# Six gate chunks of a hybrid decoder layer formed from seven half-size block products

**Trace summary.** How to read it: one execution, slowest core, us unless ns; L and a number is a source line. 1 busy time by engine, 2 the same in 40 slices (tenths; PEclk the granted TensorE clock), 3 DMA queues, 4 the chain that set the end, 5 groups by cost and what they waited for, 6 DMA issues and landing times.

```text
span 605.7 us, 12195 instructions
## 1 busy us (share of the span) xinstructions
PE 595.6 (98%) x4987; PEld 554.3 (92%) x4987; DVE 315.4 (52%) x656; ACT 281.0 (46%) x575; POOL 97.2 (16%) x182
## 2 busy tenths in 40 slices
PE   8999999999999999999999999999999999999996
PEld 7999999888989999999988877799999999998675
DVE  4953113787414884575545547557544444345232
ACT  6964343576446422433654546473623423322143
POOL 2000100000013224656642332000000000010000
PEclk9999999999999999999999999999999999999999
DMA  8545542220235765777455624023532532260012
GB/s 292 167 125 194 170 157 91 70 71 2 70 123 185 253 196 183 233 221 240 135 197 170 201 91 149 30 71 105 169 110 70 162 118 70 83 212 23 0 38 104
DMA packets 58442, 81.02 MB, mean 134 GB/s; under 512 B 4602, under 2 KB 48178, under 8 KB 58131
## 3 DMA queue, kind: packets, MB, share of 16 engines
q1 hardware_dynamic: 49394, 54.28, 27.6%
q0 software_dynamic: 8848, 25.71, 13.4%
q10 hardware_dynamic: 144, 0.26, 0.1%
HBM read 72.99 MB, written 7.24 MB: 132 GB/s over the span
## 4 chain that ended last, share of the span: by engine, by line
PE 91%; DVE 3%; ACT 2%; DMA 2%; issue 1%; SPq 0%; ACTq 0%
PE pj L781 21%; PE pj L782 20%; PE pj L783 20%; PE pt_bank L889 3%; PE ps L792 2%; PE ps L781 2%; PE po_bank L933 2%; PE ps L782 2%; PE ps L783 2%; PE ps L873 2%; PE po_bank L916 1%; PE ps L1157 1%; PE ps L1158 1%; PE ps L1156 1%; DMA w_raw<-in_w_mem_kv 1%; DMA region<-in_mem_prompt 1%
## 5 line engine op out<-in xcount | busy, mean ns | idle before, releaser
L781 PE MATMUL pj<-xh,w_hi 128*128 128x260 f32 x1024 | 294.1, 287 | 0.1
L782 PE MATMUL pj<-xh,w_lo 128*128 128x260 f32 x1024 | 289.2, 282 | 0.0
L783 PE MATMUL pj<-xl,w_hi 128*128 128x260 f32 x1024 | 289.0, 282 | 0.0
L781 PEld LDWEIGHTS pj<-xh,w_hi 128*128 128x128 f32 x1024 | 192.8, 188 | 5.4 <-issue 4.2
L782 PEld LDWEIGHTS pj<-xh,w_lo 128*128 128x128 f32 x1024 | 192.8, 188 | 0.2
L783 PEld LDWEIGHTS pj<-xl,w_hi 128*128 128x128 f32 x1024 | 192.9, 188 | 0.0
L1563 DVE TENSOR_TENSOR w_lo<-w_raw,w_hi 128x1024 fp32r<-128x1024 f32 x76 | 90.3, 1221 | 138.4 <-ACT w_hi L1204 138.4
L1204 ACT ACTIVATE w_hi<-w_raw 128x1024 fp32r<-128x1024 f32 x76 | 76.8, 1049 | 0.1
L1275 ACT ACTIVATE gate<-pj 128x260 f32<-128x260 f32 x44 | 17.0, 386 | 65.9 <-PE pj L783 65.9
L1275 ACT ACTIVATE region<-pj 128x260 f32<-128x260 f32 x28 | 10.8, 386 | 47.8 <-PE pj L783 47.8
L1332 ACT ACTIVATE work<-pt_bank 128x512 f32<-128x512 f32 (+3 forms) x40 | 21.3, 532 | 19.7 <-PE pt_bank L889 19.0
(11 more groups left out here) (377 smaller groups left out, 973.0 us busy)
## 6 DMA issues: line engine op xcount, KB each, us to landing
w_raw<-in_w_in SPq DMA_DIRECT2D x64, 512.0 KB, 4.4
ring<-in_cache_diff_kv POOLq DMA_DIRECT2D x24, 256.0 KB, 3.4
w_raw<-in_w_out SPq DMA_DIRECT2D x8, 512.0 KB, 4.7
ring<-in_cache_mem_kv POOLq DMA_DIRECT2D x12, 256.0 KB, 3.9
out<-stage SPq DMA_DIRECT2D x11, 256.0 KB
w_raw<-in_w_mem_kv SPq DMA_DIRECT2D x4, 512.0 KB, 7.7
region<-in_x_prompt SPq DMA_DIRECT2D x4, 512.0 KB, 10.1
out<-narrow SPq DMA_DIRECT2D x8, 256.0 KB
```

What stands on the lines that cost most here:

```text
L781: pe.matmul(out, wh, mh, start=(i == 0), stop=False)
L782: pe.matmul(out, wl, mh, start=False, stop=False)
L783: last = pe.matmul(out, wh, ml, start=False, stop=(i == n - 1))
```

**Starting point.**

| what | value |
|---|---|
| time, median of 3 | 607.61 us (606.82 to 607.87) |
| profiled execution, its own time | 607.34 us |
| its span in the profile | 605.7 us, 12195 instructions |
| TensorE matmul (PE) busy | 595.6 us, 98%, 4987 matmuls |
| weight load (PEld) busy | 554.3 us, 92% |
| VectorE (DVE) busy | 315.4 us, 52% |
| ScalarE (ACT) busy | 281.0 us, 46% |
| granted TensorE clock, mean | 0.998 of full speed |

**Task.**

```python
h = rms_norm(x, g_norm) @ w_in
qa, ka, va, za, qkv_b, zb, qm, zm, gates = jnp.split(h, IN_SPLIT_POINTS, axis=-1)
...
p_a = (o_a.reshape(b, t, A_WIDTH) * jax.nn.silu(za)) @ w_proj_a
p_b = (o_b.reshape(b, t, B_WIDTH) * jax.nn.silu(zb)) @ w_proj_b
p_m = (o_m.reshape(b, t, M_WIDTH) * jax.nn.silu(zm)) @ w_proj_m
g = jax.nn.sigmoid(gates).reshape(b, t, N_BRANCH, D_MODEL)
mixed = g[:, :, 0] * p_a + g[:, :, 1] * p_b + g[:, :, 2] * p_m
return x + mixed @ w_out
```

**Patch.** Six of the eight gate chunks after chunk 21 (22, 26, 30, 23, 27, 31) are each seen as a 2x2 block matrix (two halves of the 256 output rows, two halves of the 1024 inputs) times 2x2 blocks of x (two halves of the inputs, two halves of the 520 columns). The product is formed from seven block products of 4 x 3 matmuls of 128x260 instead of eight (a variant of Strassen's scheme by Winograd). For each such chunk VectorE makes four sums of weight blocks (128x512 elements each), and adds seven times 128x260 elements from the product banks; ScalarE copies the first product and takes the sigmoid of both row halves afterwards. The four sums of x blocks are made once, during chunks 25 and 29, in nine VectorE operations of 128x4x260 and four splits. The split weights of this part lie in a ring of eight quarters (128x512), filled eight entries ahead, each split by one ScalarE and one VectorE operation. The seven products use five of the projection's banks and the two banks pj0 and pj1. The output weights are all split after the gates: chunk 0 in the last gate chunk, chunk 1 during the last mixing.

```diff
--- before.py
+++ after.py
...
-        early_out = [("out", m - 1)] if m in (1, 2) else []
-        third += [("in", j) for j in gates_of(m)[:-1]] + early_out + [("in", gates_of(m)[-1]), ("proj", m)]
-    return first, beside_a, second, beside_bm, third, [("out", 2), ("out", 3)]
+        third += [("in", j) for j in gates_of(m)] + [("proj", m)]
+    return first, beside_a, second, beside_bm, third, [("out", c) for c in range(4)]
+
+
+HALVED = (22, 26, 30, 23, 27, 31)
+PIECES = ("w11", "w12", "s2", "s3", "s1", "s4", "w22")
...
+    STRAS = [POS["in", j] for j in HALVED]
+    NQ = len(PIECES)
+
+    RING, E0 = [], {}
+    for n in range(N_THIRD, N_OUT):
+        E0[n] = len(RING)
+        RING += [(n, p) for p in (PIECES if n in STRAS else ((0, 0), (0, 1), (1, 0), (1, 1)))]
...
+    def ring_at(e):
+
+        return (1 + e // 4) % 2, 4 * (e % 2), 128 * (e % 4 // 2)
+
+    def w_at(n, kt, tile):
+
+        if n < N_THIRD:
+            return n % 2, kt, 128 * tile
+        slot, k0, c0 = ring_at(E0[n] + 2 * tile + kt // 4)
+        return slot, k0 + kt % 4, c0
+
...
+        PRODUCTS = [w[:, 0:HALF] for w in (*bank[0:5], pj[0], pj[1])]
...
+        def wait_raw_used(eng, m):
+
+            n, half = divmod(m, 2)
+            if n < N_THIRD + 2:
+                wait_low(eng, m)
+            elif n >= N_OUT:
+                eng.wait_ge(s_lo, out_made(m))
+            elif n in STRAS and half == 0:
+                eng.wait_ge(s_ws, 4 * STRAS.index(n) + 3)
+                wait_made(eng, E0[n])
+            else:
+                wait_made(eng, E0[n] + (NQ - 1 if n in STRAS else 2 + half))
...
+            def block_product(out, e, high, low_, kx, part):
+
+                slot, k0, c0 = ring_at(e)
+                wait_made(pe, e)
+                for i in range(4):
+                    wh, wl = w_hi[:, slot, k0 + i, c0:c0 + 128], w_lo[:, slot, k0 + i, c0:c0 + 128]
+                    mh, ml = high[:, kx + i, part], low_[:, kx + i, part]
+                    pe.matmul(out, wh, mh, start=(i == 0), stop=False)
+                    pe.matmul(out, wl, mh, start=False, stop=False)
+                    last = pe.matmul(out, wh, ml, start=False, stop=(i == 3))
+                last.then_inc(s_q, 1)
+
+            def project_halved(n, m):
+
+                v = STRAS.index(n)
+                e = E0[n]
+                out = PRODUCTS
+                every = slice(0, HALF)
+
+                def sums(i):
+                    if v == 0:
+                        pe.wait_ge(s_xsl, X_ORDER.index(i) + 1)
+                    return XSUM[i]
+
+                def wait_added(k):
+                    if v:
+                        pe.wait_ge(s_u, NQ * (v - 1) + k)
+                pe.wait_ge(s_mx, 4 * m - 1)
+                pe.wait_ge(s_cp, v)
+                block_product(out[0], e, xh, xl, 0, first_half)
+                wait_added(1)
+                block_product(out[1], e + 1, xh, xl, 4, first_half)
+                wait_added(2)
+                block_product(out[2], e + 2, *sums(2), 0, every)
+                wait_added(3)
+                pe.wait_ge(s_mx, 4 * m)
+                block_product(out[3], e + 3, *sums(3), 0, every)
+                wait_added(5)
+                block_product(out[4], e + 4, *sums(1), 0, every)
+                wait_added(6)
+                pe.wait_ge(s_ev, U0[STRAS[0]])
+                block_product(out[5], e + 5, xh, xl, 4, second_half)
+                wait_added(7)
+                block_product(out[6], e + 6, *sums(4), 0, every)
+
             for m in range(4):
                 for j in gates_of(m):
+                    if POS["in", j] in STRAS:
+                        project_halved(POS["in", j], m)
+                        continue
                     for k in range(4):
                         project_unit(POS["in", j], k)
...
-                wait_low(pe, 2 * n + 1)
+                if m == 0:
+                    wait_low(pe, 2 * n + 1)
                 for tile in range(2):
                     for hf in range(2):
+                        if m and hf == 0:
+                            wait_made(pe, E0[n] + 2 * tile + 1)
                         i = 4 * m + 2 * tile + hf
...
                         else:
                             pe.wait_ge(s_ol, 2 + i)
                         for br, kts in enumerate(((0, 1, 2, 3), (4, 5), (6, 7))):
+                            if br == tile == 0 and n - 1 in STRAS:
+                                pe.wait_ge(s_u, NQ * STRAS.index(n - 1) + (5 if hf else 2))
                             last = product(bank[3 * (i % 2) + br][:, 0:HALF],
-                                           [(W_SLOT[n], kt, 128 * tile, 128, kt, a, b) for kt in kts], oh, ol)
+                                           [(*w_at(n, kt, tile), 128, kt, a, b) for kt in kts], oh, ol)
                         last.then_inc(s_pp, 1)
...
+            def hi_entry(e):
+
+                if e >= len(RING):
+                    return
+                n, p = RING[e]
+                wait_entry_used(act, e - 8)
+                if p in PIECES and p[0] == "s":
+                    act.wait_ge(s_ws, 4 * STRAS.index(n) + int(p[1]))
+                else:
+                    m = 2 * n + (int(p[2]) - 1 if p in PIECES else p[1])
+                    act.wait_ge(s_raw[m % 3], RAW_AT[m])
+                act.activation(entry(w_hi, e), entry_source(e), ACT.Copy).then_inc(s_hi, 1)
...
+            def gate_halved(n, m, mix_left):
+
+                v, br, e = STRAS.index(n), (SEQ[n][1] - 20) // 4, E0[n] + 8
+                act.wait_ge(s_q, NQ * v + 1)
+                if v:
+                    act.wait_ge(s_u, NQ * (v - 1) + 2)
+                act.activation(p_1, PRODUCTS[0], ACT.Copy).then_inc(s_cp, 1)
+                if mix_left is not None:
+                    mix_high(mix_left)
+                for i in range(6):
+                    hi_entry(e + i)
+                if n == STRAS[-1]:
+                    hi_split(N_OUT)
+                act.wait_ge(s_u, NQ * v + 6)
+                act.activation(gate[:, br, 0, :], gate[:, br, 0, :], ACT.Sigmoid).then_inc(s_ev, 2)
+                hi_entry(e + 6)
+                act.wait_ge(s_u, NQ * v + 7)
+                act.activation(gate[:, br, 1, :], gate[:, br, 1, :], ACT.Sigmoid).then_inc(s_ev, 2)
...
+            def weight_sums(e):
+
+                n, p = RING[e]
+                v = STRAS.index(n)
+                done = [ssum[:, v % 2, i, :, :] for i in range(4)]
+                w11, w21, w12, w22 = (raw_block(n, half, tile) for half in range(2) for tile in range(2))
+                if p == "s2":
+                    for half in range(2):
+                        m = 2 * n + half
+                        dve.wait_ge(s_raw[m % 3], RAW_AT[m])
+                    dve.tensor_tensor(done[0], w21, w22, ALU.add).then_inc(s_ws, 1)
+                    dve.wait_ge(s_ws, 4 * v + 1)
+                    dve.tensor_tensor(done[1], done[0], w11, ALU.subtract).then_inc(s_ws, 1)
+                elif p == "s3":
+                    dve.tensor_tensor(done[2], w11, w21, ALU.subtract).then_inc(s_ws, 1)
+                elif p == "s4":
+                    dve.wait_ge(s_ws, 4 * v + 2)
+                    dve.tensor_tensor(done[3], w12, done[1], ALU.subtract).then_inc(s_ws, 1)
+
+            def lo_entry(e):
+
+                if e + 1 < len(RING) and RING[e + 1][0] in STRAS:
+                    weight_sums(e + 1)
+                if e >= len(RING):
+                    return
+                dve.wait_ge(s_hi, made(e))
+                dve.tensor_tensor(entry(w_lo, e), entry_source(e), entry(w_hi, e).bitcast(f32),
+                                  ALU.subtract).then_inc(s_lo, 1)
...
+            def x_sum(i):
+
+                out = XRAW[i]
+                if i == 3:
+                    b12_h, b12_l = block(0, 1)
+                    b22_h, b22_l = block(1, 1)
+                    link(dve.tensor_tensor(out, b22_h, b12_h, ALU.subtract))
+                    link(dve.tensor_tensor(out, out, b22_l, ALU.add))
+                    dve.tensor_tensor(out, out, b12_l, ALU.subtract).then_inc(s_xs, 1)
+                elif i == 2:
+                    high, low_ = block(0, 0)
+                    dve.wait_ge(s_xs, 1)
+                    link(dve.tensor_tensor(out, XRAW[3], high, ALU.add))
+                    dve.tensor_tensor(out, out, low_, ALU.add).then_inc(s_xs, 1)
+                else:
+                    high, low_ = block(1, 1) if i == 1 else block(1, 0)
+                    dve.wait_ge(s_xs, 2)
+                    link(dve.tensor_tensor(out, high, XRAW[2], ALU.subtract))
+                    dve.tensor_tensor(out, out, low_, ALU.add).then_inc(s_xs, 1)
...
+            def lo_sum(i):
+
+                dve.wait_ge(s_xsh, X_ORDER.index(i) + 1)
+                dve.tensor_tensor(XSUM[i][1], XRAW[i], XSUM[i][0].bitcast(f32), ALU.subtract).then_inc(s_xsl, 1)
...
+            def add_halved(n):
+
```

(224 more changed lines are left out.)

47 lines of the change are left out of this document (31 added, 16 removed).

**Effect.** Change in run time: -0.91%.

The changed kernel takes 602.0 us (median of 4, 601.66 to 603.16) against 607.33 us before: a ratio of 0.9909 with a 95% interval of 0.9885 to 0.9933, so it is 5.3 us faster. The profiled execution is the slowest of the four, 603.16 us, with a span of 601.5 us. In it TensorE ran at a low granted clock for some 4 us near the start, long before the changed code, and its first branch projection starts 1.0 us later than before the change (410.31 us against 409.28).

A forecast was written before the change was run, and what follows sets the result against it. TensorE was taken as the bound, with VectorE becoming a second: 8.5 us saved, 5 us of it returning as waits, so 607.6 - 3.5 = 604.0 us, range 600.0 to 608.8 us; faster by over 0.2% with 0.68.

The forecast's parts named there:

- 72 x 118 ns = 8.5 us: In six gate chunks, 12 of 96 matmuls each are left out, saving 8.5 us of TensorE time, all on the path.
- VectorE becomes a second bound: From chunk 25 on, VectorE, in order and nearly full, limits too; single chunks run without stalls, projections tolerate some 3 us.
- what comes back: Of the 8.5 us saved, an estimated 5 us return as waits of TensorE for VectorE.
- VectorE's work from chunk 25 to the end of the last projection: About 124 us of VectorE against 116 us of TensorE; overlap of operations may bring it to 116 to 120 us.
- The output projection was to start late: After the last gate chunks, the last mixing also carries 2.4 us of output splits, so the output projection starts late.
- The other side: VectorE does not overlap operations; its 124 us chain and some 2 us of handoffs set the pace: about 609 us; slower, 0.16.

The follow-up runs named there:

- the ring alone: Against the kernel before: ring of quarters and late output splits, no halved chunks, first output split behind the last gate chunk; 609.94 us against 607.75.
- eight products: The changed kernel with the seventh block product of each of the six chunks formed twice; 611.03 us against 607.75 for the kernel before.
- the ring alone with the early split: Ring of quarters and late output splits, no halved chunks, first output split inside the last gate chunk; 607.61 us against 606.71 for the kernel before.

**Why the prediction was right, and where its sizes were off.**

**The main cause: 72 matmuls fewer on the engine that sets the pace.** The prediction took 72 x 118 ns = 8.5 us off TensorE, which was busy all the time there. Measured, the two stretches of three halved chunks (22, 26, 30 and 23, 27, 31) went from 34.36 to 30.27 and 30.28 us, 8.2 us together. It is the matmuls and not the rest of the change: with the seventh block product formed twice, so that each chunk has its 96 matmuls again with all of VectorE's new work, those stretches took 34.6 and 34.5 us and the kernel 611.0 us; with the ring of quarters and the late output splits but no halved chunk, and the first output split placed inside the last gate chunk, the kernel took 607.6 us against 606.7 before.

**That VectorE becomes a second bound, which shows at the projections and not in the chunks, was right.** TensorE stays busy in the halved chunks, and waits in the branch projections (projection m is that of round m), where the third of four units needs the banks that the first mixing frees, and for 0.2 us each at the first product behind projections 1 and 2. VectorE works in program order, and for the first 6.3 us of projection 1 it was still busy with sums and splits of x and of weights, so that TensorE stood for 1.6 us. Without the nine operations that form the sums of x projection 1 was back at its old 11.5 us, and the kernel took 599.9 us. With the weight sums reduced to 64 columns projection 2 went from 12.1 to 11.5 us and projection 1 from 13.7 to 12.5. The 0.6 us at projection 2 have a second candidate, which the prediction did not name: there VectorE stood for 1.2 us until a load of weights landed that the first of the next sums needs, and with the smaller sums that wait was gone as well. No run here separates the two.

**The step that was too large is what comes back: 5 us were forecast, 2.9 us were measured** (projection 1: 2.2, projection 2: 0.6, projection 0: 0.1), hence 602.0 us and not 604.0. The 5 us were an estimate and not a sum; it rested on two readings that were too dark.

- VectorE's work from chunk 25 to the end of the last projection was put at 116 to 120 us with overlap, 124 without. It was busy for 110.7 us. Its records there add up to 123.3 us, so the sum of lengths came out and the overlap was too small: 12.6 us instead of 4 to 8. Where an operation does not wait for the one before it, it starts 0.60 us after it although the record is 0.68 us long (128x512). Here the sum of the records' lengths overstates the chain by a tenth; the spacing in the timeline gives its price. That 124 and 123.3 agree so closely is partly chance: the forecast's rounds and chunks have four and seven quarter splits throughout, while the last chunk makes three and the last round none (some 5.5 us too much); on the other hand the output splits in that stretch take 4.9 us (four records of 1.22 us), of which the forecast named 2.4.
- The output projection was to start late because the last mixing also carries 2.4 us of output splits. It did not: it takes 51.90 us before and after, and nothing holds it up. The last round has none of the four quarter splits that the forecast gave to every round (4 x 0.69 = 2.8 us), so the output splits stand in their place and not on top; in projection 3 VectorE was busy for 9.4 of 11.5 us. The fear itself was sound: in the kernel without halved chunks that had this split behind the last gate chunk, TensorE stood for 1.4 us in the output projection, and the kernel took 609.9 us against 607.75 before.

**The other side** asked for VectorE to set the pace with operations that do not overlap and a chain of 124 us, for a time of about 609 us; they do overlap, and with 110.7 us of work in a stretch of 120.7 us that condition was not met.

**What to carry to other kernels.**

Leaving out matmuls on a saturated TensorE pays in full as long as the engine that makes up for them keeps up in each stage, not on average: here VectorE went from 29 to 36% to over 90% busy without a stall of TensorE in the chunks, and most of the loss came at the one place where work done once (the sums of x) was packed ahead of something TensorE waits for. So budget the helping engine stage by stage, by the spacing of its operations, and put one-off work where its order in the program delays nothing; leaving the sums of x out was measured (599.9 us), moving them was not. When a part of a change is taken out for a test, look where its other parts end up: a split that stood behind a chunk instead of inside it cost 1.4 us of waiting by itself.

**What the hardware showed that was not expected.**

The granted TensorE clock near the start differs from one profiled execution to the next. Windows of the profiled execution after, and below it those of before:

```profile
14.00:16.00 2.00, 2.00 (x12) 2.00 (x12) 2.00 (x5) 2.00 (x5) 0.00 (x0) 0.61 1.04 402
16.00:18.00 2.00, 2.00 (x12) 2.00 (x12) 1.97 (x5) 1.94 (x7) 0.00 (x0) 0.54 0.98 292
```

```profile
14.00:16.00 2.00, 2.00 (x18) 1.87 (x18) 2.00 (x6) 1.97 (x5) 0.00 (x0) 1.00 1.01 394
16.00:18.00 2.00, 2.00 (x18) 1.89 (x17) 1.93 (x5) 1.97 (x6) 0.00 (x0) 1.00 1.01 309
```

The clock (the figure behind the POOL column) is granted at 0.61 and 0.54 on average there, close to the lower of its two levels of 1.2 and 2.4 GHz, with 12 matmuls in 2 us where the other execution had 18. Just before it TensorE had done short matmuls with waits between them, as in the other execution, only that the wait before one set of transposes was 0.68 us instead of 0.37. That wait alone does not decide: in the kernel without the sums of x the clock fell too (0.91 on average from 15 to 30 us), with no wait over 0.2 us before the transposes, and in the kernel with the seventh product formed twice it stayed at 1.00, with one of 1.3 us.

What the fall costs is not settled either. The first branch projection began at 409.28, 409.44 and 409.33 us in the three executions that kept the clock (the kernels before, with the ring alone, and with eight products); at 410.31, 409.38 and 409.17 us in three with 0.90 to 0.92 from 15 to 30 us (the changed kernel, without the sums of x, and the ring alone with the early split); and at 412.18 us in the one with 0.81, without the weight sums. A short fall thus went with anything from nothing to 1 us, and in the changed kernel's execution some 0.8 us were lost before the clock fell: one and the same set of matmuls starts at 13.98 us there and at 13.16 us before the change. A difference of a few us between two kernels is therefore better read from stages in the trace than from single executions.

The Trainium skill, "TensorE: Matmul & The Clock Gate", section "Part 1: The HAM clock gate", says that the gate lets through 1.2 or 2.4 GHz and that the same kernel gets another number of slow matmuls from run to run. The record agrees: the four executions of the changed kernel had a mean granted clock of 0.994, 0.999, 1.000 and 0.999. No run here shows what starts the fall.
